# Input tiles 4 to 23 of a convolution layer: ten pairs of seven block products, with the weight sums on GpSimd

**Trace summary.** How to read it: one execution, slowest core, us unless ns; L and a number is a source line. 1 busy time by engine, 2 the same in 40 slices (tenths; PEclk the granted TensorE clock), 3 DMA queues, 4 the chain that set the end, 5 groups by cost and what they waited for, 6 DMA issues and landing times.

```text
span 1815.3 us, 19730 instructions
## 1 busy us (share of the span) xinstructions
PE 1772.2 (98%) x7373; PEld 1006.8 (55%) x7373; DVE 966.8 (53%) x2263; ACT 443.7 (24%) x1077; POOL 81.1 (4%) x94
## 2 busy tenths in 40 slices
PE   6999999999999999999999999999999999999997
PEld 3675564458654644583446845789854444344432
DVE  4876678886888666668975443368540001000001
ACT  2221342103762322212224322223021111111111
POOL 0000000000001000005500000000010000000000
PEclk9999999999999999999999999999999999999999
DMA  9545103261204333411213410543659999999993
GB/s 400 217 172 210 70 24 127 100 252 67 94 1 160 117 133 145 177 40 63 76 46 140 175 58 6 209 179 141 257 236 426 427 428 428 427 428 427 427 428 162
DMA packets 31692, 367.65 MB, mean 203 GB/s; under 512 B 3707, under 2 KB 3820, under 8 KB 6380
## 3 DMA queue, kind: packets, MB, share of 16 engines
q1 hardware_dynamic: 31596, 366.36, 50.6%
HBM read 365.26 MB, written 1.09 MB: 202 GB/s over the span
## 4 chain that ended last, share of the span: by engine, by line
PE 61%; DVE 5%; issue 1%; ACT 0%; POOL 0%; DVEq 0%; POOLq 0%; ACTq 0%
PE bank L3974 12%; PE bank L2682 8%; PE bank L4011 6%; PE bank L1425 4%; PE bank L3995 3%; PE bank L3949 3%; PE bank L1252 3%; PE bank L3224 2%; PE bank L2058 2%; PE bank L1874 2%; PE bank L3780 2%; PE bank L1554 1%; PE bank L2971 1%; PE bank L1576 1%; PE bank L3600 1%; PE bank L2297 1%
## 5 line engine op out<-in xcount | busy, mean ns | idle before, releaser
L426 DVE SCALAR_TENSOR_TENSOR product<-slot,cond_rows 128x1024 f32<-128x1024 f32 x160 | 199.3, 1246 | 19.7 <-DMA slot<-panels_dram 13.9
L2682 PE MATMUL bank<-hT,slot 128*128 128x512 f32 (+1 forms) x448 | 168.9, 531 | 0.0
L4051 DVE SCALAR_TENSOR_TENSOR hT<-hT,bank 128x512 f32<-128x512 f32 x16 | 11.0, 688 | 259.6 <-ACT hT L4086 259.6
L2682 PEld LDWEIGHTS bank<-hT,slot 128*128 128x128 f32 x448 | 83.3, 190 | 70.5 <-issue 67.4
L4011 PE MATMUL bank<-slot,hT 128*64 128x512 f32 x256 | 92.1, 595 | 0.0
L3974 PE MATMUL bank<-slot,scratch 128*64 128x512 f32 x256 | 90.6, 592 | 0.0
L2464 PE MATMUL bank<-slot,hT 128*128 128x512 f32 x192 | 82.7, 592 | 0.0
L4011 PE MATMUL bank<-late_slots,hT 128*64 128x512 f32 x208 | 70.8, 595 | 1.0 <-ACT hT L4090 1.0
L2775 DVE SCALAR_TENSOR_TENSOR short<-bank,vecs,short 128x254 f32<-128x254 f32 (+1 forms) x96 | 41.9, 478 | 54.8 <-ACT short L2739 53.8
L3974 PE MATMUL bank<-late_slots,scratch 128*64 128x512 f32 x208 | 69.9, 592 | 0.0
L2058 PE MATMUL bank<-slot,hT 128*128 128x320 f32 (+1 forms) x192 | 62.4, 486 | 0.0
(11 more groups left out here) (545 smaller groups left out, 3393.4 us busy)
## 6 DMA issues: line engine op xcount, KB each, us to landing
slot<-panels_dram SPq DMA_DIRECT2D x91, 2048.0 KB, 9.8
late_slots<-panels_dram SPq DMA_DIRECT2D x40, 2048.0 KB, 20.3
slot<-panels_dram SPq DMA_DIRECT2D x40, 1024.0 KB, 5.2
branch_slot<-panels_dram SPq DMA_DIRECT2D x9, 2048.0 KB, 23.5
slot<-panels_dram SPq DMA_DIRECT2D x4, 1536.0 KB, 6.4
mod_slot<-panels_dram SPq DMA_DIRECT2D x4, 1024.0 KB, 9.1
mod_slot<-panels_dram SPq DMA_DIRECT2D x2, 2048.0 KB, 23.2
gate_rows_all<-gate_rows_dram SPq DMA_DIRECT2D x4, 1024.0 KB, 4.6
```

Source lines behind the costliest of these rows:

```text
L426: last = m.nc.vector.scalar_tensor_tensor(out=m.product[:], in0=m.slot(panel)[:, c * D:(c + 1) * D], scalar=1.0, in1=m.cond_rows[:, s, :], ...
L2682: last = nc.tensor.matmul(bank(g)[:, tokens], m.slot(i)[:, k * 512 + g % 4 * P:k * 512 + (g % 4 + 1) * P], m.hT[:, k, tokens], start=k == ...
```

**Timings so far.**

| | us |
|---|---|
| timed, median of 3 | 1818.81 |
| timed, lowest to highest | 1818.8 to 1819.72 |
| the profiled execution, its span | 1815.3 |
| TensorE busy in the span | 1772.2 (98%) |
| VectorE busy | 966.8 (53%) |
| ScalarE busy | 443.7 (24%) |
| GpSimd busy | 81.1 (4%) |
| TensorE busy from 584 to 765 us, the 24 tiles | 178.75 of 181.00 |
| the same from 665 to 690 us | 25.00 of 25.00 |
| one column step of VectorE (L426), mean | 1.25 |
| one VectorE addition 128x256 in the gates (L1311), mean | 0.42 |
| one ScalarE centre tap 128x256 (L2739), mean in this stage | 0.56 |

**Task.**

```python
def short_conv(u, w, bias):
    n = u.shape[1]
    p = C_SHORT // 2
    up = jnp.pad(u, ((0, 0), (p, p), (0, 0)))
    y = bias
    for j in range(C_SHORT):
        y = y + up[:, j:j + n] * w[j]
    return y
...
        p = h @ w_in
        u = short_conv(p[..., :(C_ORDER + 1) * C_WIDTH], conv_w, conv_b)
        gate = p[..., (C_ORDER + 1) * C_WIDTH:]
        v, *gx = jnp.split(u, C_ORDER + 1, axis=-1)
...
    mx = cond_x @ w_mod[layer] + b_mod[layer]
    shift_x, scale_x, gate_x = jnp.split(mx[:, None, :], 3, axis=-1)
```

**Change tried.** Tiles 0 to 3 stay as they are. Tiles 4 to 23 are taken as ten pairs; a pair is a block matrix of two halves of the inputs, two halves of the tokens and two channel tiles, and is computed by seven block products of four matmuls with 256 columns, in place of 16 matmuls with 512. Four token sums are made once by VectorE, one ahead of the tiles and three between the fourth plain tile's matmuls and its taps; four weight sums of 128x512 for each pair are made by GpSimd, which had no work here. The partial products add up in PSUM where they can; ScalarE copies three of them and fills one quarter, VectorE makes three additions (`take`) per pair. The products of gates follow as before, with fewer token sums of their own. The column steps that belong to the context stream of the last layer's gate, eight in all, fall away; the others are dealt out anew (`COLUMNS`). In the gates' part two preparations on the filter weights come one pair later.

```diff
+def streams_of(layer, n):
+    return 1 if layer == DEPTH - 1 and n >= 8 else 2
...
+        self.steps = [(panel, 2 * n, c, s, c == 1 and s == streams_of(l, n) - 1)
+                      for panel, l, n in work for c in range(2) for s in range(streams_of(l, n))]
+        self.first_steps = {panel: next(i for i, step in enumerate(self.steps) if step[0] == panel) for panel, _, _ in work}
...
-            panel, first = self.work[self.at // 4]
-            c, s = self.at % 4 // 2, self.at % 2
-            if self.at % 4 == 0:
+            panel, first, c, s, ends = self.steps[self.at]
+            if self.first_steps[panel] == self.at:
...
+class LaterGates(ProductGates):
+    SUMS = ((1, 0), (2, 0), "fourth", (3, 0), (4, 0)) + tuple((i, j) for j in range(1, 4) for i in (1, 2, 3, 4))
...
+class TileProducts:
+    FIRST, SECOND, THIRD, FOURTH, FIFTH, SIXTH, SEVENTH = range(1, 8)
+    OPEN, BODY, CLOSE = (SECOND, FIFTH, SIXTH, SEVENTH), (FIFTH, SIXTH, SECOND, SEVENTH), (THIRD, FOURTH)
+    C11, C22, C12 = range(1, 4)
...
+        self.ready, self.copied, self.taken, self.filled, self.summed, self.summed_by_pool = (Since(m.sig(of)) for of in (
+            "projected_in_psum", "odd_part_copied", "heads_read", "half_filled", "part_summed", "combined_by_pool"))
+        n = len(pairs)
+        self.order = [(0, self.FIRST)]
+        for j in range(n):
+            self.order += [(j, i) for i in (self.BODY if j else self.OPEN)] + ([(j + 1, self.FIRST)] if j + 1 < n else [])
+            self.order += [(j, i) for i in self.CLOSE]
+        tokens_of = [("token", i) for i in (1, 2, 4)]
+        early = [("token", 3)] + [(0, i) for i in (1, 2) if i not in by_pool] + tokens_of
+        late = [(j, i) for j in range(n) for i in ((3, 4) if j == 0 else (1, 2, 3, 4)) if i not in by_pool]
+        self.sums, self.pool_sums = early + late, [(j, i) for j in range(n) for i in (1, 2, 3, 4) if i in by_pool]
...
+    def sum_tokens(self, dve, i):
+        v, of = self.m.nc.vector, self.tokens
+        if i != 3:
+            self.wait_sum(dve, ("token", {1: 3, 2: 1, 4: 2}[i]))
+        for part in range(2):
+            a11, a12, a21, a22 = (self.token_block(high, odd, part) for odd in range(2) for high in range(2))
+            if i == 3:
+                last = v.tensor_tensor(of[3][part], a11, a21, ALU.subtract)
+            elif i == 1:
+                last = v.tensor_tensor(a21, a21, a22, ALU.add)
+            elif i == 2:
+                last = v.tensor_tensor(of[2][part], a21, a11, ALU.subtract)
+            else:
+                last = v.tensor_tensor(of[4][part], a12, of[2][part], ALU.subtract)
+        last.then_inc(self.summed.sem, self.summed.one())
+    def sum_weights(self, eng, engine, j, i):
+        by_pool = i in self.by_pool
+        b11, b21, b12, b22 = (self.weight_block(j, high, odd) for odd in range(2) for high in range(2))
+        t1, t2, t4 = self.weights[1][j % 2], self.weights[2][j % 2], self.weights[4]
+        if i == 1:
+            eng.wait_ge(*self.m.loaded(self.pairs[j][0]))
+            if j >= 2:
+                eng.wait_ge(self.ready.sem, self.product(j - 2, self.FIFTH))
+            ins = engine.tensor_tensor(t1, b12, b11, ALU.subtract)
+        elif i == 2:
+            if j >= 2:
+                eng.wait_ge(self.ready.sem, self.product(j - 2, self.SIXTH))
+            self.wait_sum(eng, (j, 1))
+            ins = engine.tensor_tensor(t2, b22, t1, ALU.subtract)
+        elif i == 3:
+            self.wait_sum(eng, (j, 1))
+            ins = engine.tensor_tensor(b12, b22, b12, ALU.subtract)
+        else:
+            if j:
+                eng.wait_ge(self.ready.sem, self.product(j - 1, self.FOURTH))
+            self.wait_sum(eng, (j, 2))
+            ins = engine.tensor_tensor(t4, b21, t2, ALU.subtract)
+        if by_pool:
+            ins.then_inc(self.summed_by_pool.sem, self.summed_by_pool.one())
+        else:
+            ins.then_inc(self.summed.sem, self.summed.one())
...
+    def run(self, bank, weights, tokens, opens, closes):
+        for k in range(4):
+            last = self.m.nc.tensor.matmul(bank, weights[:, k, :], tokens(k), start=opens and k == 0,
+                                           stop=closes and k == 3, skip_group_check=not opens)
+        last.then_inc(self.ready.sem, self.ready.one())
+    def matmuls(self, pe, j, i):
+        made = lambda n: lambda k: self.tokens[n][k // 2][:, k % 2]
+        raw = lambda high, odd: lambda k: self.raw(high, odd, k)
+        low = self.half(self.low[j % 2][:, :], 0)
+        middle, high = (self.pair(x[j % 2][:, 0:N]) for x in (self.middle, self.high))
+        if i == self.FIRST:
+            if j >= 2:
+                pe.wait_ge(self.filled.sem, self.filled.at(j - 1))
+            pe.wait_ge(*self.m.loaded(self.pairs[j][0]))
+            self.run(middle, self.weight_block(j, 0, 0), raw(0, 0), True, True)
+        elif i == self.FIFTH:
+            self.wait_sum(pe, ("token", 1), (j, 1))
+            if j >= 2:
+                pe.wait_ge(self.taken.sem, self.taken_at(j - 2, self.C12))
+            self.run(high, self.weights[1][j % 2], raw(0, 1), True, True)
+        elif i == self.SIXTH:
+            self.wait_sum(pe, ("token", 2), (j, 2))
+            pe.wait_ge(self.copied.sem, self.copied_at(j, self.FIRST))
+            self.run(middle, self.weights[2][j % 2], made(2), False, True)
+        elif i == self.SECOND:
+            self.run(low, self.weight_block(j, 1, 0), raw(1, 0), True, True)
+        elif i == self.SEVENTH:
+            self.wait_sum(pe, ("token", 3), (j, 3))
+            pe.wait_ge(self.copied.sem, self.copied_at(j, self.SIXTH))
+            self.run(middle, self.weight_block(j, 0, 1), made(3), False, True)
+        elif i == self.THIRD:
+            self.wait_sum(pe, ("token", 4))
+            pe.wait_ge(self.copied.sem, self.copied_at(j, self.FIFTH))
+            self.run(high, self.weight_block(j, 1, 1), made(4), False, True)
+        else:
+            self.wait_sum(pe, (j, 4))
+            pe.wait_ge(self.taken.sem, self.taken_at(j, self.C22))
+            self.run(middle, self.weights[4], raw(1, 1), False, True)
+    def keep(self, act, j, i):
+        read_by = {self.FIRST: self.C11, self.FIFTH: self.C22, self.SIXTH: self.C12}[i]
+        act.wait_ge(self.ready.sem, self.product(j, i))
+        if j:
+            act.wait_ge(self.taken.sem, self.taken_at(j - 1, read_by))
+        bank = (self.high if i == self.FIFTH else self.middle)[j % 2]
+        self.m.nc.scalar.activation(self.kept[i], bank[:, 0:N], ACT.Copy).then_inc(self.copied.sem, self.copied.one())
+    def fill(self, act, j):
+        act.wait_ge(self.ready.sem, self.product(j, self.FOURTH))
+        self.m.nc.scalar.activation(self.half(self.low[j % 2][:, :], 1), self.pair(self.middle[j % 2][:, 0:N]), ACT.Copy) \
+            .then_inc(self.filled.sem, self.filled.one())
+    def take(self, dve, j, part):
+        v = self.m.nc.vector
+        kept = {i: self.pair(block) for i, block in self.kept.items()}
+        middle, high = (self.pair(x[j % 2][:, 0:N]) for x in (self.middle, self.high))
+        low, upper = self.half(self.low[j % 2][:, :], 0), self.uppers[j % 2]
+        if part == self.C11:
+            dve.wait_ge(self.ready.sem, self.product(j, self.SECOND))
+            dve.wait_ge(self.copied.sem, self.copied_at(j, self.FIRST))
+            ins = v.tensor_tensor(low, low, kept[self.FIRST], ALU.add)
+        elif part == self.C22:
+            dve.wait_ge(self.ready.sem, self.product(j, self.SEVENTH))
+            dve.wait_ge(self.copied.sem, self.copied_at(j, self.FIFTH))
+            ins = v.tensor_tensor(self.half(upper, 1), middle, kept[self.FIFTH], ALU.add)
+        else:
+            dve.wait_ge(self.ready.sem, self.product(j, self.THIRD))
+            dve.wait_ge(self.copied.sem, self.copied_at(j, self.SIXTH))
+            ins = v.tensor_tensor(self.half(upper, 0), high, kept[self.SIXTH], ALU.add)
+        ins.then_inc(self.taken.sem, self.taken.one())
...
+        FFN_AT = (2, 5)
...
+        COLUMNS = (3, 3, 2, 4, 4, 2, 4, 4, 3, 3)
+        order = list(range(PLAIN)) + [c for j in range(PAIRS) for c in (PLAIN + 2 * j + 1, PLAIN + 2 * j)]
+        upper_at, lower_at = (lambda j: PLAIN + 2 * j), (lambda j: PLAIN + 2 * j + 1)
+        turn_bank = lambda n: ps[4 + n] if n < 2 else ps[2 + n % 2]
...
+            def turn(n):
+                pe.wait_ge(conved.sem, conved.at(n + 1))
+                if n >= 4:
+                    bank_read(pe, n - 2)
+                for t in range(NT):
+                    last = nc.tensor.transpose(turn_bank(n)[:, t * P:(t + 1) * P], uc[:, order[n] % 2, t * P:(t + 1) * P], m.ident[:, :])
+                last.then_inc(turned.sem, turned.one())
...
+            for g in range(PLAIN):
+                channels(g, slice(N, 2 * N)).then_inc(ready.sem, ready.one())
                 if g >= 1:
...
+                    turn(g - 1)
+            tiles.matmuls(pe, 0, tiles.FIRST)
```

(211 more changed lines are left out.)

118 lines of the change are left out of this document (70 added, 48 removed).

**Effect.** Change in run time: +1.2%.

| | before | after |
|---|---|---|
| timed, median (4 runs each) | 1819.26 us | 1841.34 us |
| lowest to highest | 1818.8 to 1819.72 | 1840.59 to 1844.21 |
| ratio, 95% interval | | 1.012, 1.0106 to 1.0134 |
| span of the profiled execution | 1815.3 | 1842.3 |
| first plain matmul to first product of the gates | 584.8 to 765.9: 181.1 us | 587.0 to 790.2: 203.2 us |

A forecast was written before the change was run, and what follows sets the result against it. TensorE, busy 25.00 of 25.00 us, was taken to bound the stage; 16.6 us saved by block products, less 3.3 for the start and 1.5 for angle reductions and scattered waits, left 11.8 us: 1807 us, range 1803 to 1813.

The forecast's parts named there:

- the strongest way to the other side: VectorE's in-order queue comes late by over 1.7 us in every pair, giving 1823 us; slower by over 0.2% had 0.06.
- The products: In the ten pairs of tiles, seven block products replace two plain tiles: 1.66 us saved per pair, 16.6 us in all.
- The sum: Whole change: 16.6 us saved, less 3.3 at the beginning and 1.5 for angle reductions and scattered waits, gives 11.8 us.
- GpSimd's sums: Four weight sums per pair, 5.1 us of 13 us, mostly hidden; a VectorE sum beside one still took 0.69 us.
- The start: First two pairs: four short TensorE waits (fifth product, fourth tile's transposes, fourth product, a pair's first transposes), 3.3 us.

**Why the prediction was wrong.**

The kernel came out at 1841.3 us; 1807 was predicted, with 1803 to 1813 as range, and it became slower and not faster, beyond even the 1823 us that stood for the strongest way to the other side.

The cause: VectorE and GpSimd hindered each other. A VectorE operation with both tensor operands in SBUF and a GpSimd sum with its operands in SBUF did not run at the same time: they took turns, one instruction each. GpSimd's burst of four sums (5.5 us) was set off by the end of a pair's last product, just when VectorE came to the taps of the pair's first tile, the only taps that read an SBUF row. The four taps took 5.09 us in place of 1.78. TensorE waited for them in six pairs, 1.3 to 2.7 us each and 13.8 us in all, and 7.4 us more in the two pairs with an angle reduction; with all of these waits but the one of 1.3 us its granted clock went down for some microseconds. With GpSimd's burst only held back until those taps were done, the kernel took 1811.2 us, 30.1 us less than the changed one; with the sums moved to VectorE 1811.8 us; with those taps reading PSUM beside the same burst (other data, so for its time alone) 1816.3 us.

The Trainium skill, page "SBUF — State Buffer", section "Who interferes with whom", states the rule: a VectorE instruction with two SBUF inputs contends with a GpSimd instruction that reads SBUF, because its second input comes through the read interface that the two share, and the contention is an exclusive lock. By that rule a tap waits for at most one GpSimd sum, and the traces agree: 1.25 us a tap (median, 0.48 undisturbed), 1.27 us a sum; and 0.47 us with PSUM as one input.

Step by step:

1. The products were to save 16.6 us, and the whole change 11.8. The products are right: one every 1.73 us when nothing waits, and from one pair's transposes to the next 13.02 us in the best case (736.61 to 749.63 us, burst held back) where 12.96 was reckoned. The sum is right too, for a kernel without the collision: with the burst held back the stage from the first plain matmul to the first gate product took 169.9 us in place of 181.1, 11.2 us less. The timed runs show 8.2 of these. In the profiled execution 3.0 us were lost again behind the stage (1052.4 us in place of 1049.4), a term that the prediction put at nothing; in the four other profiled executions of the changed kernel and its variants it was 1.3 to 2.7 us. Why is open; the granted clock was down once there (0.66 from 1340 to 1345 us), the kernel before has 1.00 in every fortieth of its span.
2. GpSimd's sums were to be hidden, because a VectorE sum beside one still took 0.69 us. This step failed: their cost was put at nothing, and the same kernel with the same sums out of the taps' way was 30.1 us faster. The row that it rested on was a VectorE addition whose first operand was a PSUM bank (`product_sums<-bank,product_sums`), and so was of the kind that does not collide. The new taps of a pair's first tile (`short<-scratch,vecs,short`), the angle reductions and the column steps have their tensors in SBUF. The evidence was of another case than the one in question, and the operands in the row said so. The right case stood in the same trace: at 857.75 us a VectorE product of 128x1024 with both sources in SBUF (`u<-u`) took 2.28 us beside a GpSimd sum of 1.25 us, and 1.23 us at 842.73 us, where GpSimd fell idle as it began.
3. A wait of TensorE was taken to cost its own length. This was not said, but the sum supposed it. The clock made most waits dearer: with the wait filled by five needless matmuls in each of nine pairs the kernel took 1833.7 us, 7.6 us less, although the transposes came no sooner behind the products.
4. The strongest way to the other side was to be VectorE's in-order queue, late by over 1.7 us in every pair. The symptom was near, with waits of 2.4 us; the cause named was not. Column steps and additions ahead of the taps were not at fault: with 2.7 us more work per pair in that same queue, and GpSimd idle, the kernel was 29.5 us faster than the changed one.
5. The start was to cost 3.3 us, by four short waits. With the burst held back TensorE waited 0.88 and 0.90 us for the taps of the second and third plain tile, 0.51 us ahead of a product, 0.61 us for the fourth plain tile's taps and 0.19 us for the first of a pair: 3.1 us, of which the kernel before had 0.8. The size was about right (2.3 us net), but the two longest waits lie ahead of those that were named.

How the 33.3 us between the stage as changed (203.2) and with the burst held back (169.9) divide: the waits listed for TensorE from 600 to 800 us, 24.1 against 3.5 us, make 20.6 us. The rest, 12.7 us, is the clock: TensorE is busy for 177.48 us in the one stage and 164.46 in the other with the same matmuls, 13.0 us more. It fits that 9.8 us came back in the profiled stage when the waits were filled, with matmuls that cost an estimated 3.0 us of their own.

**What to carry to other kernels.**

Before work is given to GpSimd, list the VectorE operations that will run beside it by where their operands lie: two-tensor operations with one of them in PSUM went on undisturbed, those with both in SBUF were stretched by whole GpSimd instructions, and so was an operation with one tensor source (`ffn<-ffn`) in SBUF, whatever the engines' busy shares say (54% and 7% here). If they must share a stretch, place GpSimd's burst beside VectorE work that reads PSUM or that nobody awaits: a single wait on the consumer's signal turned 22 us lost into 8 us gained. When a row of another stage is taken as proof that two engines do not disturb each other, its operands must be of the same kind as those of the new pair.

**What the runs showed of the hardware that was not expected.**

- A VectorE tap with both tensors in SBUF (128x256, 0.48 us alone) took 1.25 us in the median beside GpSimd sums, up to 1.50 us; two of three operations of an angle reduction went from 0.42 to 1.37 us. The same tap with a PSUM operand took 0.47 us beside the same sums.
- Two sources in SBUF are not needed for it: the last operation of an angle reduction (TENSOR_SCALAR, 128x256, source and result the same SBUF tile) took 1.24 us beside a GpSimd sum in place of 0.29.
- The other way round, a GpSimd sum of 1.27 us took 2.27 us when a VectorE column step held it up, and the next column step 2.17 us in place of 1.22: they alternate, one instruction each.
- A single idle stretch of TensorE of 2.45 us, behind a pair's products at full clock, was followed by a granted clock of 0.53 from 696 to 698 and 0.62 from 698 to 700 us, and a product took 3.23 us in place of 1.89. The Trainium skill, page "TensorE: Matmul & The Clock Gate", Part 1, describes a gate that gives half or full rate by how busy the engine has recently been; the trace agrees, with a fall from 2.4 to 1.2 GHz and back.
